# Gate work of an expert layer moved up by six blocks, and the last low halves of its first section made on VectorE instead of GpSimd

## The diff under test

The five block numbers of the gates' schedule become smaller: the exponentials of the prompt rows go from block 22 to 16, the gate matmuls from blocks 25 to 37 to blocks 19 to 31, the exponential of the sample rows from 43 to 39, and the transfer of the sample's expert numbers from 46 to 45. VectorE makes the low halves of the first section's peer_u blocks from block 40 on, which GpSimd did, so it does eight blocks of four pieces more, behind `gates_of(2)` in its program order; the waits of the loads and of TensorE follow, and the loads of the last four of these blocks are written out where a loop did them. The first `weighted` product goes between blocks 46 and 47.

```diff
-GATE_EXP, GATE_FIRST, GATE_LAST, SAMPLE_EXP, SAMPLE_IDS = 22, 25, 37, 43, 46
+GATE_EXP, GATE_FIRST, GATE_LAST, SAMPLE_EXP, SAMPLE_IDS, DVE_FROM = 16, 19, 31, 39, 45, 40
...
-        B_DVE = b_block(0)
+        B_DVE = a_block(0) + DVE_FROM
...
             for s in range(SECTIONS):
-                with sp.Fori(0, SECS[s] // SLOTS) as i:
+                first = DVE_FROM // SLOTS + 1 if s == 0 else SECS[s] // SLOTS
+                with sp.Fori(0, first) as i:
                     turn("peer_u", SEC_AT[s], a_block(s), i)
+                for i in range(first, SECS[s] // SLOTS):
+                    turn("peer_u", SEC_AT[s] + SLOTS * i, a_block(s) + SLOTS * i, 0)
...
-            weighted(0, 0)
+            for b in range(DVE_FROM, SECS[0]):
+                for q in range(4):
+                    low(a_block(0) + b, q)
+                if b == SECS[0] - 2:
+                    weighted(0, 0)
...
                 for q in range(4):
-                    if s == 0:
+                    if s == 0 and b < DVE_FROM:
                         pe.wait_ge(S["w_lo"], i * 16 + (4 * (a_block(s) + b - B_PQ) + q + 1))
                     else:
                         pe.wait_ge(S["v_lo"], i * 16 + (4 * (a_block(s) + b - B_DVE) + q + 1))
```

## The program it belongs to

```python
T = 256 + 64          # prompt rows and sample rows, D = 2048
def peer_ffn(x, w_peer_q, peer_keys, peer_u, peer_v):
    q = (xt @ w_peer_q).reshape(T, 8, 2, 128)
    s = einsum('thcd,hcnd->thcn', q, peer_keys)          # scores of 2 x 128 keys per head
    sv, si = top_k(s, 16)
    cand = sv[:, :, 0, :, None] + sv[:, :, 1, None, :]   # 256 candidates per head
    fv, fp = top_k(cand, 16)
    eidx = take_along_axis(si0 * 128 + si1, fp)          # expert numbers, 8 x 16 per row
    g = softmax(fv)
    act = gelu(einsum('td,thkd->thk', xb, peer_u[eidx]))
    return einsum('thk,thkd->td', g * act, peer_v[eidx])
```

## The kernel as it stood

| what | before |
|---|---|
| median of 3 runs | 2265.9 us (2263.95 to 2267.52) |
| span of the profiled execution | 2266.6 us |
| TensorE matmul busy | 2176.7 us (96%) |
| TensorE weight load busy | 1914.0 us (84%) |
| VectorE busy | 1715.1 us (76%) |
| ScalarE busy | 1111.8 us (49%) |
| GpSimd busy | 597.7 us (26%) |
| mean granted TensorE clock | 0.988 |

### One profiled run, no edit

The page is one execution under the profiler, slowest core; times in us unless marked ns, Lnnn a source line. Parts: engine busy times, 40 slices in busy tenths (PEclk is TensorE's granted clock), DMA queues, the critical chain, the costliest instruction groups (busy, mean ns, idle before and its releaser), DMA issues.

```text
span 2266.6 us, 34675 instructions
## 1 busy us (share of the span) xinstructions
PE 2176.7 (96%) x12692; PEld 1914.0 (84%) x12692; DVE 1715.1 (76%) x2968; ACT 1111.8 (49%) x2085; POOL 597.7 (26%) x459
## 2 busy tenths in 40 slices
PE   7898899899999989999999999999999999999998
PEld 7786787778899989999988888888888888888887
DVE  8957974665566982888398888777778888888966
ACT  4232445654544544554455554555555554555554
POOL 4003320000176897558311111111101111112100
PEclk9999999999999999999999999999999999999999
DMA  6543237223443444776888997888778988888864
GB/s 228 128 119 108 88 98 233 81 88 114 175 159 131 161 161 171 223 232 220 279 340 350 366 365 298 316 319 331 283 287 352 365 349 334 309 328 313 335 227 153
DMA packets 127302, 539.37 MB, mean 238 GB/s; under 512 B 27873, under 2 KB 62161, under 8 KB 66449
## 3 DMA queue, kind: packets, MB, share of 16 engines
q1 hardware_dynamic: 61888, 358.62, 44.3%
q0 software_dynamic: 20656, 141.68, 15.2%
q10 hardware_dynamic: 44640, 37.56, 5.4%
HBM read 507.02 MB, written 28.38 MB: 236 GB/s over the span
## 4 chain that ended last, share of the span: by engine, by line
PE 54%; issue 19%; POOL 12%; DVE 12%; ACT 1%; DMA 0%; POOLq 0%; ACTq 0%; DVEq 0%
POOL w_parts L509 12%; PE psum L1952 10%; PE psum L1973 10%; PE psum L1974 10%; PE psum L1975 10%; PE psum L1953 5%; DVE experts L930 5%; DVE w_parts L930 4%; PE psum L1613 1%; PE psum L1615 1%; DVE experts L1522 1%; PE psum L1614 1%; ACT w_parts L538 1%; DVE x_parts L945 1%; PE psum L1689 1%
## 5 line engine op out<-in xcount | busy, mean ns | idle before, releaser
L538 ACT ACTIVATE w_parts<-ring 128x512 fp32r<-128x512 f32 x1296 | 806.8, 630 | 829.9 <-PE psum L1975 340.4
L930 DVE TENSOR_TENSOR w_parts<-ring,w_parts 128x512 fp32r<-128x512 f32 x1040 | 700.9, 691 | 384.2 <-ACT w_parts L538 378.8
L1952 PE MATMUL psum<-x_parts,w_parts 128*128 128x512 f32 x1280 | 452.7, 398 | 3.3 <-DVE w_parts L930 1.5
L1589 PE MATMUL psum<-x_parts,w_parts 128*128 128x256 f32 (+1 forms) x1344 | 411.6, 306 | 25.0 <-POOL w_parts L509 13.6
L509 POOL TENSOR_TENSOR w_parts<-ring,w_parts 128x512 fp32r<-128x512 f32 x256 | 361.2, 1424 | 196.7 <-ACT w_parts L538 191.2
L1973 PE MATMUL psum<-w_parts,h_parts 128*128 128x512 f32 x1024 | 399.7, 390 | 3.7 <-DVE h_parts L930 2.7
L1974 PE MATMUL psum<-w_parts,h_parts 128*128 128x512 f32 x1024 | 399.1, 390 | 0.0
L1975 PE MATMUL psum<-w_parts,h_parts 128*128 128x512 f32 x1024 | 398.9, 390 | 0.0
L1591 PE MATMUL psum<-x_parts,w_parts 128*128 128x256 f32 (+1 forms) x1344 | 397.2, 296 | 0.0
L1590 PE MATMUL psum<-x_parts,w_parts 128*128 128x256 f32 (+1 forms) x1344 | 397.1, 295 | 0.0
L1953 PE MATMUL psum<-x_parts,w_parts 128*128 128x256 f32 x1280 | 358.6, 280 | 0.0
(11 more groups left out here) (236 smaller groups left out, 2552.2 us busy)
## 6 DMA issues: line engine op xcount, KB each, us to landing
ring<-in_peer_u SPq DMA_DIRECT2D x128, 1024.0 KB, 4.8
ring<-in_peer_v SPq DMA_DIRECT2D x128, 1024.0 KB, 5.2
ring<-in_w_in SPq DMA_DIRECT2D x32, 1024.0 KB, 4.9
ring<-in_w_out SPq DMA_DIRECT2D x16, 1024.0 KB, 4.8
ring<-in_w_pq SPq DMA_DIRECT2D x16, 1024.0 KB, 4.8
g_tmp<-experts ACTq DMA_DIRECT2D x16, 1024.0 KB, 6.1
experts<-g_tmp ACTq DMA_DIRECT2D x16, 1024.0 KB, 8.0
experts<-in_xT SPq DMA_DIRECT2D x8, 640.0 KB, 9.2
```

Source lines behind the costliest of these rows:

```text
L538: act.activation(w_parts[:, q, 0, :], ring[:, b % SLOTS, 512 * q:512 * (q + 1)], ACT.Copy).then_inc(S["w_hi"], 1)
L930: return dve.tensor_tensor(out, a, b, op)
L1589: pe.matmul(out, w_parts[:, q, 0, c], moving(0), start=start, stop=False)
L1952: pe.matmul(bank(b % 2), w_parts[:, q, 0, 128 * d:128 * d + 128], both_of(dc), start=dc == 0, stop=False)
```

## Measured

The edit hardly moved the run time (+0.24%).

| what | before | after |
|---|---|---|
| median | 2266.0 us (2263.95 to 2267.54, 6 runs) | 2272.08 us (2267.72 to 2274.41, 6 runs) |
| ratio, after to before | | 1.0024, 95% interval 1.0013 to 1.0035 |
| span of the profiled execution | 2266.6 us | 2272.6 us |
| first section, gelu of block 0 to gelu of block 47 | 353.01 us | 359.42 us |

The account below looks back on a forecast made before the run. The prediction took TensorE to bound the blocks where the change acts, so VectorE as maker gains nothing. It added a 4.2 us bubble at block 40 to 2265.9 us, or 2270 us; predicted 2269.5 us, range 2262 to 2274.

Parts of the forecast that it names:

- TensorE, not the maker of the low halves, sets the pace of these blocks: First section, blocks without gates: twelve matmuls at 0.12 us per high piece, 5.76 us a block; a faster maker gains nothing.
- The feared other side: Blocks 40 to 47: GpSimd sets the pace in several, VectorE saves 0.3 us in each of 32 pieces; 2260 us.
- the gate work costs the same six blocks earlier: Exponentials and gate products keep their order; the same gate matmuls cost the same in blocks 19 to 31.
- The prompt rows' selections: First two groups' top-16 work, expected to be finished by block 16.
- TensorE's idle time of about 4 us: Late in the section, GpSimd's pieces beside VectorE's last selection: about 4 us idle moves to blocks 33 to 38 and stays.
- the wait arises at block 40: VectorE's first low half comes after the sample's gates are normalized, behind ScalarE's exponential; TensorE loses about 4.2 us.
- the estimate of 0.9: Three small operations of VectorE between the sample's exponential and block 40's first low half, estimated at 0.9 us.
- the few tenths of signalling: Part of the bubble at block 40, added to exponential, VectorE's small operations and one low half: a few tenths of a us.
- the sum, 2265.9 + 4.2 us: Whole kernel: time before plus the bubble at block 40, which TensorE cannot make up; 2270 us.
- the three outcomes: Whole kernel: faster by over 0.2% 0.17, within 0.2% 0.45, slower by over 0.2% 0.38.

## Review

### Why the prediction was right in its mechanism and 2 us short in its sum

The main cause: in the changed kernel VectorE makes the low halves from block 40 on, behind the normalization of the sample's gates in its program, and that waits for an exponential that ScalarE issues only when block 39's last product has released block 40's last high piece. TensorE stands idle for 4.20 us before block 40, by the starts of its matmuls a loss of 4.36 us, and then takes 21 steps at half clock, which costs 2.12 us more (about 2.0 us of it by the clock, as a kernel with matmuls in the wait shows). Together that is 6.48 us; the first section grew by 6.41 us (353.01 to 359.42 us) and the median by 6.1 us (2266.0 to 2272.08 us). With the exponential one block earlier, and all else as in the changed kernel, it took 2266.14 us, beside 2267.17 us of the kernel before, and the section 352.96 us.

- That TensorE, not the maker of the low halves, sets the pace of these blocks: right. Blocks take 5.76 us with either maker, and with VectorE as maker of blocks 40 to 47 and no wait, the section is as long as before within 0.05 us. The feared other side, 0.3 us gained in each of 32 pieces, was not there.
- That the gate work costs the same six blocks earlier: right. The prompt rows' selections, expected to be done by block 16, were: VectorE ended them at 840.96 us and then waited 8.98 us for the exponentials. With the gate schedule moved alone the kernel took 2266.29 us, beside 2267.17 us of the kernel before, and the section 352.97 us. TensorE's idle time of about 4 us during the sample's selection moved along and stayed: three waits for GpSimd's low halves, 4.1 us together, end between 1054 and 1065 us before and between 1018 and 1029 us after.
- That the wait arises at block 40 and is as long as gelu, table load, one exponential, three small operations and one low half: right, forecast as 4.2 us. TensorE's last matmul of block 39 ends at 1047.43, and from there it takes 2.56 us to the exponential's end (forecast 2.6 us); the three operations take from 1050.03 to 1050.85 (0.82 us; the estimate of 0.9 named no row), and TensorE starts 0.75 us after the first low half began at 1050.88. The traced wait is 4.20 us. The sum was closer than its terms: 2.6, 0.9 and 0.69 us make 4.19 us already, which leaves nothing for the few tenths of signalling, and measured are 2.56, 0.82 and 0.69 us and 0.13 us for all the gaps between. The high piece ahead of the exponential is block 40's last, not block 39's as the forecast calls it; both names mean the piece that the end of block 39 releases, so the time doesn't change. VectorE as maker from block 44 with the old gate schedule shows the same 4.20 us, at block 44.
- The step that failed is the sum, 2265.9 + 4.2 us: it gave 2270 us (2269.5 us as the one number forecast) where 2272.08 us was measured, and it ended where the wait ended, as if TensorE came back at full pace. The missing term is the clock. The granted clock was 1.00 before the wait, 0.74 on average in it and 0.50 behind it, that is 1.2 instead of 2.4 GHz, and matmuls started 0.213 instead of 0.12 us apart until 1056.27. This made a loss of 4.4 us into one of 6.4 us. The Trainium skill, page "TensorE: Matmul & The Clock Gate", section "Part 1: The HAM clock gate", says that the throttled state is the default and that activity releases it; the trace agrees, with 0.50 after the idle stretch and full pace again from 1056.27 on. With 34 matmuls run in the wait, whose output nobody reads, the clock stayed at 1.00 and 2.00 us of the section's loss were gone, 357.42 instead of 359.42 us.
- The result lies within the forecast's range, 2262 to 2274 us, by the margin left on that side and not by a term for the clock. Of the three outcomes the forecast gave most, 0.45, to a change within 0.2%; the measured 0.24% fell to the next, slower by over 0.2%, with 0.38. The median alone couldn't tell 4.2 from 6.4 us, since the interval of its ratio spans 0.13% to 0.35%, or about 3 to 8 us; the section's 6.41 us can.

The trace before held the sign of the missing term: behind the prompt rows' exponentials, where TensorE waits 3.46 us for the first one-hot matrices, the granted clock (0.66 and 0.91 in the rows) fell too:

```profile
899.00:903.00 4.00, 2.73 (x13) 2.74 (x14) 3.97 (x5) 0.60 (x1) 0.00 (x0) 0.66 0.54 229
903.00:907.00 4.00, 4.00 (x33) 4.00 (x33) 3.75 (x4) 1.83 (x3) 0.88 (x1) 0.91 0.00 0
```

The forecast counted the gate work there as unchanged, rightly, but didn't carry its clock over to the new wait.

What the time outside the section does stays open: in the profiled execution after, the section starts 1.35 us earlier, and what follows it is 0.9 us longer. With matmuls in the wait it is 1.0 us longer there too, while with the exponential one block earlier it is 0.4 us shorter.

### What to carry to other kernels

When work moves to another engine, look at what stands ahead of it in that engine's program order: a fast maker that stands behind a late dependency can be worse than a slow one that is free to go on. Here VectorE stood still for 17.73 us with nothing left to do but wait for an exponential of 0.31 us, which could have come a block earlier: that kernel's section took 352.96 us, beside 353.01 us before. And when you price a wait of TensorE, look in the profile at the granted clock behind similar waits, and add what the half clock costs after it.

### What the hardware showed that was not expected

One idle stretch of 4.2 us in a section at 1.00 of the clock cost half as much again behind it: the next 21 matmuls of 128x256 took 4.64 us instead of 2.52 us. Matmuls whose output nobody reads, run in the wait, kept the clock at 1.00, and the section came out 2.00 us shorter though TensorE did 34 matmuls more. At half clock a step is 0.213 us, which is 256 columns at 1.2 GHz; at full clock it is 0.12 us, which is more than half of 0.213 us, so the half clock makes this stream 1.78 times slower (0.213 / 0.12), not twice.
